# Two heads in one product in retention's sample step, first loads in halves, and the result stored from SyncE

### What does this kernel compute?

```python
h = x @ w_in
...
o, s_new = retention_chunk(q, k, v, ret_prev, log_gamma)   # s_new = s_prev*gamma + k^T v
...
b_out = jax.nn.silu(g) * o
...
return (yp, ys, ...)                                       # y: 520 rows of 1024
```

### Which lines change?

The first half of x and weight block 0 are each loaded as two transfers of four contraction tiles, with semaphores of their own; the first group waits for the first two, and again in the middle of its contraction. In the sample step a buffer `QPAIR` holds, for each pair of heads, the query of the even head in rows 0 to 63 of column 0 and that of the odd head in rows 64 to 127 of column 1, with zeros elsewhere, so that one product with 128 rows and two columns does what two did; VectorE clears and fills it. The stores of y are issued by SyncE, each when its tile is ready.

```diff
+        QPAIR = view(SM, 372, 2, NS, 2)
...
-                    for h in range(2):
-                        sp.dma_start(X[:, :, h * HALF:(h + 1) * HALF], a["x"][:, h]).then_inc(S(f"ld_x{h}"), 16)
-                        load(h)
+                    half = KT // 2 * BW
+                    sp.dma_start(X[:, 0:4, 0:HALF], a["x"][:, 0, 0:4]).then_inc(S("ld_first"), 16)
+                    sp.dma_start(W[:, 0, 0:half], w_src["ab_in"][0][:, 0:half]).then_inc(S("ld_first"), 16)
+                    sp.dma_start(X[:, 4:8, 0:HALF], a["x"][:, 0, 4:8]).then_inc(S("ld_x0"), 16)
+                    sp.dma_start(W[:, 0, half:2 * half], w_src["ab_in"][0][:, half:2 * half]).then_inc(S("w_in0"), 16)
+                    sp.dma_start(X[:, :, HALF:T], a["x"][:, 1]).then_inc(S("ld_x1"), 16)
+                    load(1)
...
+            for n, t in enumerate(ORDER):
+                sp.wait_ge(S("z_rows"), NT + n + 1)
+                w = P if t < NCH else NS
+                sp.dma_start(o["y"][t * P:t * P + w, :], XT[0:w, t, :]).then_inc(S("st_out"), 16)
+            sp.wait_ge(S("st_out"), 16 * NT)
...
-                pe.wait_ge(*arrived(PROJ.block0[name] + m // 2))
+                if g:
+                    pe.wait_ge(*arrived(PROJ.block0[name] + m // 2))
+                else:
+                    pe.wait_ge(S("ld_first"), 32)
...
                 for k in range(KT):
+                    if g == 0 and k == KT // 2:
+                        pe.wait_ge(S("ld_x0"), 16)
+                        pe.wait_ge(S("w_in0"), 16)
...
-            for h in (0, 2, 1, 3):
+            for q in range(2):
                 for b in range(NS):
-                    r = slice(64 * (h % 2), 64 * (h % 2) + 64)
-                    last = mm(bank(3 - h % 2)[:, (h // 2) * NS + b:(h // 2) * NS + b + 1], SR[r, h // 2, b, :], HT_[r, h // 2, SEQ + b:SEQ + b + 1])
+                    last = mm(bank(3)[:, 2 * (q * NS + b):2 * (q * NS + b) + 2], SR[:, q, b, :], QPAIR[:, q, b, :])
...
+            V.memset(QPAIR, 0.0)
...
+                for odd in range(2):
+                    rows = slice(64 * odd, 64 * odd + 64)
+                    last = V.tensor_copy(QPAIR[rows, :, :, odd], HT_[rows, 0:2, SEQ:T])
                 last.then_inc(S("ret_qdec"), 1)
...
-                copy(RO[:, odd::2, SEQ:T], bank(3 - odd)[:, 0:2 * NS].rearrange("p (h b) -> p h b", h=2)).then_inc(S("rs_o_out"), 1)
+                copy(RO[:, odd::2, SEQ:T], bank(3)[:, 0:4 * NS].rearrange("p (h b o) -> p h b o", h=2, o=2)[:, :, :, odd]).then_inc(S("rs_o_out"), 1)
...
-            for n, t in enumerate(ORDER):
-                act.wait_ge(S("z_rows"), NT + n + 1)
-                if t < NCH:
-                    store(o["y"][t * P:(t + 1) * P, :], XT[:, t, :])
-                else:
-                    store(o["y"][SEQ:T, :], XT[0:NS, t, :])
```

More of the change, by code:

```diff
@@ L788, in _ @@
             pe.wait_ge(S("ps_zero"), 1)
-            proj("ab_in", X, lambda m, h, pos: pe.wait_ge(S(f"ld_x{pos}"), 16) if pos < 2 else None,
+            proj("ab_in", X, lambda m, h, pos: pe.wait_ge(S("ld_x1"), 16) if pos == 1 else None,
                  {7: windows, 10: lambda: rotate(0), 11: lambda: rotate(1), 12: lambda: rotate(2), 13: lambda: both(lambda: rotate(3), lambda: mix_pool(0)),
@@ L1485, in decayed_queries @@
                 for q in range(2):
-                    last = V.tensor_tensor(QDEC[:, q, :].rearrange("p (c i) -> p c i", c=NCH), HT_[:, q, 0:SEQ].rearrange("p (c i) -> p c i", c=NCH),
+                    V.tensor_tensor(QDEC[:, q, :].rearrange("p (c i) -> p c i", c=NCH), HT_[:, q, 0:SEQ].rearrange("p (c i) -> p c i", c=NCH),
                                            bc(cst("qdec")[:, q * P:(q + 1) * P], 1, NCH), ALU.mult)
+                for odd in range(2):
+                    rows = slice(64 * odd, 64 * odd + 64)
+                    last = V.tensor_copy(QPAIR[rows, :, :, odd], HT_[rows, 0:2, SEQ:T])
                 last.then_inc(S("ret_qdec"), 1)
```

### What does the profiler show before the change?

One profiled execution on the slowest core, in us unless ns is written; L12 is line 12 of the kernel. 1 busy time (PEld: TensorE's weight loads), 2 busy tenths in 40 slices (PEclk: granted clock), 3 DMA queues, 4 the chain that ended last, 5 costly groups with the idle time before them and its releaser, 6 DMA issues.

```text
span 1591.1 us, 21639 instructions
## 1 busy us (share of the span) xinstructions
PE 1462.7 (92%) x8511; PEld 978.0 (61%) x8511; DVE 553.3 (35%) x1171; ACT 329.0 (21%) x758; POOL 202.6 (13%) x241
## 2 busy tenths in 40 slices
PE   7999999999998999989999989989999984989990
PEld 6888888875775333357888864448876762323330
DVE  1411244424264111124433336753515174111115
ACT  0111110212041111114100035530223032111113
POOL 0000000000002332222410000000000002353323
PEclk9999999999999999999999999989999995999995
DMA  8211331544566999885358688942425255989836
GB/s 305 81 54 57 125 114 54 212 161 160 221 252 253 361 396 391 332 323 208 135 206 328 241 329 306 380 161 98 185 106 212 106 199 208 360 352 393 327 132 174
DMA packets 84907, 357.72 MB, mean 225 GB/s; under 512 B 21833, under 2 KB 25449, under 8 KB 58177
## 3 DMA queue, kind: packets, MB, share of 16 engines
q1 hardware_dynamic: 50336, 271.23, 44.5%
q0 software_dynamic: 23584, 48.03, 8.9%
q10 hardware_dynamic: 10889, 37.10, 5.9%
HBM read 403.97 MB, written 33.11 MB: 275 GB/s over the span
## 4 chain that ended last, share of the span: by engine, by line
PE 82%; DVE 6%; DMA 4%; ACT 3%; issue 2%; SPq 1%; POOL 1%; POOLq 0%; ACTq 0%; DVEq 0%
PE PS L625 77%; PE PS L1180 2%; DMA MKV<-in_moe_w_gu,OVR 1%; DMA W<-y_rows,SLOT 1%; DMA W<-in_fox_v 1%; DVE EX L1261 1%; PE PS L706 1%; SPq L509 1%; PE PS L1202 1%; SPq L510 1%; ACT X L1929 1%; DMA W<-in_ab_w_in 0%; PE PS L957 0%; PE PS L1041 0%; DMA y_rows<-BIG 0%
## 5 line engine op out<-in xcount | busy, mean ns | idle before, releaser
L625 PE MATMUL PS<-X,W 128*128 128x260 f32 x1264 | 289.8, 386 | 13.4 <-DMA W<-in_ab_w_in 9.2
L625 PEld LDWEIGHTS PS<-X,W 128*128 128x128 f32 x1264 | 239.7, 191 | 53.5 <-issue 12.7
L625 PE MATMUL PS<-O,W 128*128 128x260 f32 x1024 | 228.8, 383 | 2.4 <-DVE O L1639 1.6
L625 PEld LDWEIGHTS PS<-O,W 128*128 128x128 f32 x1024 | 193.7, 190 | 36.9 <-issue 3.4
L1867 ACT ACTIVATE BIG<-PS 128x512 f32<-128x512 f32 (+2 forms) x161 | 75.0, 467 | 305.9 <-PE PS L625 187.0
L625 PE MATMUL PS<-W,BIG 128*64 128x512 f32 x512 | 115.7, 605 | 2.0 <-DVE BIG L1767 1.1
L2352 POOL TENSOR_TENSOR SM<-SM,O 128x5 f32<-128x5 f32 x2 | 0.4, 194 | 804.6 <-DVE SM L1717 804.6
L1772 DVE SCALAR_TENSOR_TENSOR BIG<-BIG,SM,PS 128x256 f32<-128x256 f32 x32 | 15.4, 481 | 244.8 <-ACT BIG L2207 244.8
L625 PE MATMUL PS<-MKV,BIG 128*64 128x512 f32 (+1 forms) x384 | 91.4, 525 | 1.4 <-ACT BIG L1867 1.0
L1254 DVE SCALAR_TENSOR_TENSOR X<-X,PS 128x260 f32<-128x260 f32 x64 | 27.1, 424 | 152.5 <-PE PS L625 152.5
L625 PEld LDWEIGHTS PS<-W,BIG 128*64 128x64 f32 x512 | 36.4, 139 | 70.2 <-issue 70.2
(11 more groups left out here) (326 smaller groups left out, 1733.8 us busy)
## 6 DMA issues: line engine op xcount, KB each, us to landing
W<-in_moe_w_gu SPq DMA_DIRECT2D x64, 1024.0 KB
TMP<-in_moe_w_down SPq DMA_DIRECT2D x32, 1024.0 KB
W<-in_fox_kt SPq DMA_DIRECT2D x64, 512.0 KB, 5.9
W<-in_fox_v SPq DMA_DIRECT2D x64, 512.0 KB, 6.8
W<-in_mem_kt SPq DMA_DIRECT2D x16, 1024.0 KB, 9.1
W<-in_cache_mem_v SPq DMA_DIRECT2D x16, 1024.0 KB, 8.4
y_rows<-BIG ACTq DMA_DIRECT2D x32, 512.0 KB
W<-in_mem_wkv SPq DMA_DIRECT2D x13, 1024.0 KB, 4.8
```

Of the source, the lines that this page charges most:

```text
L625: return nc.tensor.matmul(out, lhsT, rhs, start=start, stop=stop, **kw)
```

### What were the times without the change?

| what | us |
|---|---|
| median of 3 runs (lowest to highest) | 1599.18 (1591.56 to 1602.76) |
| the profiled execution, time | 1593.11 |
| the profiled execution, span | 1591.1 |
| TensorE matmul busy | 1462.7 (92%) |
| share of TensorE in the chain that ended last | 82% |
| first matmul begins | 9.23 |
| sample step on TensorE | 165.78 to 174.28 |
| stretch with granted clock 0.50 around it | 171 to 176, then 0.62 from 176 to 178 |
| ScalarE's queue issues the five stores of y | 1583.67 to 1587.79 |
| VectorE's last operation ends | 1587.43 |

### Did it help?

New time over old: 0.9936, so faster.

The changed kernel takes 1592.68 us in the median (1581.8 to 1602.88, 12 executions), the kernel before 1602.62 us in the same number of executions (1591.56 to 1605.02). The ratio is 0.9936 with a 95% interval of 0.9915 to 0.9958: about 10.3 us less (0.0064 of 1602.62), between 6.7 and 13.6.

The account below looks back on a forecast made before the run. TensorE was taken to bound the start and the sample step, VectorE the end. Gains of 2.5, 5.0, 1.6 and 0.3 us sum to 9.4 us, giving 1590 us, with 1580 to 1599 in 8 of 10 cases.

Parts of the forecast that it names:

- The sample step, predicted 5.0 us in the step and 1.6 in the work after it: Retention's sample step on TensorE: 32 two-column records replace 64, gaining 5.0 us, and the 32 records after gain 1.6.
- the predicted 3.5: Length in us taken for the new 32-record sample step, about 3 at full-clock pace, against 8.5 before.
- the 1.6 us after the step: The 32 records after the sample step, 8.6 us before, would take 6.9 because the short step ends before the clock falls.
- pace of eleven records in 1 us: TensorE's assumed rate in the sample step at full granted clock, against six at half clock.
- The first loads, predicted 2.5 us (at most 3.0): Kernel start: first product near 6.5 instead of 9.23 us; second group still waits for x's other half; gain 2.5 us.
- The stores, predicted 0.3 us: Kernel end: early row stores leave the queue sooner, but the last still waits for the last row; gain 0.3 us.
- The sum: Whole kernel: 2.5 at the start, 5.0 and 1.6 around the sample step, 0.3 at the end: 9.4 us, 0.6%.
- The strongest way to a slower kernel: Start pauses at half clock, some 4 us, and doubled weight-load cost keeps the sample step at 8.5: 1603 us; no separate chance.

### Why was the prediction right, and which of its steps was not?

The prediction was a fall of 9.4 us, to 1590 us with a range of 1580 to 1599; measured were 1592.68 us and a ratio of 0.9936, 10.3 us less (6.7 to 13.6). The main cause is the sample step. With the two-head products alone the kernel takes 1594.16 us, ratio 0.9947 (0.9921 to 0.9972), about 8.5 us less; with the split loads and the stores alone, and the old sample step, it is about 4.8 us less (0.8 to 8.8). These two add up to more than the whole, so by this count the sample step brings between 5.5 (10.3 less 4.8) and 8.5 us, and the loads and stores the rest.

**The sample step, predicted 5.0 us in the step and 1.6 in the work after it: the total is near, the split and the reasoning are not borne out.** The prediction divided 8.5 us, the old step as one trace showed it, into records at full clock and a tail at half clock, and said that a step of half the length would be over before the granted clock falls. The new step was traced in two executions in which it runs in one piece, between the old neighbours, and in both the clock fell in it, in the profiled change from 1.00 to 0.90 in 168 to 170 us and then 0.50. The step took 4.4 and 4.1 us, not the predicted 3.5, and the 32 records after it took 9.4 and 9.7 us, not 6.9; the 1.6 us after the step did not come in these two. The saving came another way. In some executions the clock falls once more, in the state update ahead of the step or just after it, and then the old step runs slower than the one trace had shown: 10.5 and 10.9 us in two traces, in a stretch of 32.8 and 34.4 us from the state update to the end of the neighbouring groups. The new step's stretch is 27.8 and 26.2 us under the same two falls. That is 6.6 us less in the mean, of which 6.4 lie in the step, and the stretch has 13.7 and 10.2 us at half clock where the old one has 17.1 and 20.5. At full clock throughout, with neighbouring groups set between the small products, the old step's 64 records take 7.3 us and the new one's 32 take 3.4: 3.9 us come from the records, and the rest from time at half clock.

That 6.6 is the predicted sum of 5.0 and 1.6 is in part luck. Where the clock falls only once, the old stretch takes 27.8 us (two traces); over all four traces of the old step in one piece the mean is 30.7 us, and against that the new one's 27.0 is 3.7 less. Both traces of the new step are of executions whose mean granted clock, 0.961, is as low as that of any of their twelve. So how the new step does in its ordinary executions, and whether it is over there before the clock falls, as the prediction had it, is not shown. Nor was its pace of eleven records in 1 us right: that count takes in records across the edges of the stretch, and 64 records in 7.3 us are 8.8 in 1 us. The 3.5 us that it took for the new step still agree with the 3.4 measured at full clock.

The executions timed say more about the ordinary case. The mean granted clock is 0.961 for the kernel before, for the split loads alone, for the stores alone and for both together; it is 0.964 with the two-head products, alone or with the rest. Over all 134 executions of the eight kernels, taken within each kernel, a mean clock 0.001 lower goes with a time 1.4 us longer, so 0.003 goes with about 4 us. That is a correlation over whole executions, not a cause shown; it fits a change that takes 3.9 us of records out and spends less time at half clock. That the long run of small products brings the clock down was tested only in the stretch itself and in one execution: the same products, with groups set between them, went at 1.00 throughout and took 21.5 instead of 27.8 us.

**The first loads, predicted 2.5 us (at most 3.0): the number is right, the limit was another.** The first product begins at 6.62 us (predicted: near 6.5), and over four profiles with the halves and four without, the second group's copy begins 2.4 us earlier (16.4 for 18.8 in the mean). The split loads alone took 1600.11 us, 2.4 us less by the ratio, within an interval that holds no change (0.9956 to 1.0014). The prediction let the second group wait for the second half of x, which has landed by 12.57 us, and go on at full pace. In the trace TensorE does not wait: it is still in the first group then, because its first records run at the slow pace (six counted in 2 us, later eleven). So 1.9 of the 2.6 us by which the first product of this pair is earlier were left at the second group's copy.

**The stores, predicted 0.3 us: right in kind.** The last store waits for VectorE's last row, as it was argued; from that row to the end of the span it is 3.1 instead of 3.7 us, 0.6 less.

**The sum.** Traced, the parts are 2.4 + 6.6 + 0.6 = 9.6 us with the sample step as it is under two falls, and 2.4 + 3.7 + 0.6 = 6.7 with the mean of all four old traces; the measured interval, 6.7 to 13.6, holds both. The strongest way to a slower kernel, a split start that pauses TensorE at half clock and weight loads of 128 rows that cost twice those of 64, did not come: TensorE did not pause, and where neighbouring groups stand between the small products a record of the new step takes 106 ns (1.70 us for 16) and one of the old step 114 ns (3.66 us for 32).

**What one pair of profiles would have misled to.** The profiled execution after ended 0.6 us later than the one before. It was 1.9 us ahead at the end of the sample step's neighbours (180.97 for 182.87), but by 512 us it was 0.9 us behind (the same product starts at 512.68 instead of 511.78), with the granted clock at 0.83, 0.86 and 0.79 in the stretches from 480 to 510 us where the execution before had 1.00. The change does nothing there. The execution before had a mean granted clock of 0.966, well above the 0.961 that is usual for it. What sets such a fall far from the change, in one execution and not in another, was not tried.

### What carries over to other kernels?

Where a row shows a long duration next to a granted clock that falls inside it, price the records at each level of the clock, and ask what the same stretch costs when the clock falls earlier: here one trace gave 8.5 us for a step that took 7.3 to 10.9. Halving a run of tiny products paid in the run itself (4.3 instead of 10.7 us in traces with two falls, 3.4 instead of 7.3 at full clock), and in those traces hardly in the work that follows it (9.5 instead of 9.7 us). Setting dense products between the tiny ones kept the clock in a traced execution where halving alone did not; with the old, twice as long run it did not keep it. And two profiles whose executions differ by 0.005 in mean granted clock cannot be subtracted from each other: compare medians, then single stretches of like clock.

### What did the runs show of the hardware that was not expected?

TensorE's granted clock fell to half although its records show it busy without a pause (2.00 of 2.00 us in every stretch around the sample step): what TensorE did in these stretches before each fall was a run of products with one or two columns, or with eight rows. With the two-column products set between dense groups it stayed at 1.00; with the one-column ones set so it still fell once, at 178.7 us. Whether it fell in or just after the state update varied, although the instructions there are the same: with each step in one piece it did in two of the four traced kernels with the old sample step, and in both with the new one. The Trainium skill, page "TensorE: Matmul & The Clock Gate", section "What's actually happening", has the two levels 1.2 and 2.4 GHz and a clock that activity releases, and says that the point at which it rises after a start varies from run to run. The trace agrees on the levels, with 0.50 and 1.00 as those between which the fractions of a stretch are means. Its section "HAM oscillation" tells of the fall after idle gaps of TensorE; here it came with no gap in the records.

At the start the rows give the granted clock as 1.00 from the first product on, yet in the changed kernel six records are counted in 2 us from 8 to 12 us and eleven from 16 us on, the same two paces as at 0.50 and 1.00 later. The trace holds no record of the clock before 12.6 us there, and none before 13.7 us in the kernel before; a stretch without a record reads 1.00. In both the pace changes just there (a record starts every 433 ns before and every 219 ns after), so the clock's row cannot be trusted ahead of its first record. The products that an earlier load set free at the start ran at the slow pace.
